# Neighbourhood attention in tiles of 8 by 16 grid cells with 384 keys each, instead of 2 by 64 cells with 512 or 640 keys

**Profiler page.** How to read it: one execution, slowest core, us unless ns; L and a number is a source line. 1 busy time by engine, 2 the same in 40 slices (tenths; PEclk the granted TensorE clock), 3 DMA queues, 4 the chain that set the end, 5 groups by cost and what they waited for, 6 DMA issues and landing times.

```text
span 3054.3 us, 38762 instructions
## 1 busy us (share of the span) xinstructions
PE 3001.5 (98%) x14552; PEld 2374.8 (78%) x14552; DVE 1968.5 (64%) x1900; ACT 1046.4 (34%) x1450; POOL 1394.9 (46%) x1100
## 2 busy tenths in 40 slices
PE   9999999998999999999999999999999999999998
PEld 7776668875878888888877777887678788888886
DVE  8989874435476777776656656121766766777764
ACT  3005773114243423322253534112652434323221
POOL 3433323330355667773323333333333556767760
PEclk9999999999999999999999999999999999999999
DMA  3111002130113423222212121422231224332331
GB/s 144 48 42 34 2 29 83 48 131 1 48 63 111 141 103 115 104 97 97 110 66 74 61 76 55 165 74 76 105 116 50 69 99 143 104 113 101 111 111 55
DMA packets 76917, 257.59 MB, mean 84 GB/s; under 512 B 7520, under 2 KB 8160, under 8 KB 74464
## 3 DMA queue, kind: packets, MB, share of 16 engines
q1 hardware_dynamic: 57696, 183.96, 17.9%
q10 hardware_dynamic: 19072, 71.60, 6.2%
HBM read 202.58 MB, written 52.95 MB: 84 GB/s over the span
## 4 chain that ended last, share of the span: by engine, by line
PE 85%; DVE 9%; ACT 2%; DMA 2%; issue 1%; POOL 1%; ACTq 0%; SPq 0%; DVEq 0%; POOLq 0%
PE psum L594 47%; PE psum L875 15%; PE psum L926 6%; PE psum L1100 3%; DVE cacc L1704 2%; PE psum L726 2%; PE psum L711 2%; PE psum L974 2%; PE psum L697 2%; DMA raw<-weights 1%; PE psum L1036 1%; PE psum L1050 1%; PE psum L1023 1%; DVE SX L1952 1%; PE psum L841 1%
## 5 line engine op out<-in xcount | busy, mean ns | idle before, releaser
L459 POOL TENSOR_TENSOR small<-par 128x1 f32<-128x1 f32 x168 | 44.8, 266 | 1137.2 <-PE psum L594 979.1
L594 PE MATMUL psum<-A_hi,w_hi 128*128 128x512 f32 x1536 | 481.7, 395 | 2.7 <-POOL w_lo L471 1.3
L594 PE MATMUL psum<-A_lo,w_hi 128*128 128x512 f32 x1536 | 473.3, 389 | 0.0
L594 PE MATMUL psum<-A_hi,w_lo 128*128 128x512 f32 x1536 | 472.9, 389 | 0.0
L465 POOL TENSOR_TENSOR w_lo<-raw,w_hi 128x1024 fp32r<-128x1024 f32 (+1 forms) x152 | 386.8, 2545 | 12.7
L594 PEld LDWEIGHTS psum<-A_hi,w_hi 128*128 128x128 f32 x1536 | 287.1, 188 | 72.8 <-issue 12.4
L594 PEld LDWEIGHTS psum<-A_hi,w_lo 128*128 128x128 f32 x1536 | 288.3, 188 | 60.3
L594 PEld LDWEIGHTS psum<-A_lo,w_hi 128*128 128x128 f32 x1536 | 288.3, 188 | 60.3
L594 PE MATMUL psum<-B_hi,w_hi 128*128 128x512 f32 x832 | 257.9, 391 | 1.1 <-DVE B_lo L2164 1.0
L594 PE MATMUL psum<-B_hi,w_lo 128*128 128x512 f32 x832 | 256.1, 389 | 0.0
L594 PE MATMUL psum<-B_lo,w_hi 128*128 128x512 f32 x768 | 236.6, 389 | 0.0
(11 more groups left out here) (338 smaller groups left out, 5626.0 us busy)
## 6 DMA issues: line engine op xcount, KB each, us to landing
raw<-weights SPq DMA_DIRECT2D x256, 512.0 KB, 3.3
hid<-TT ACTq DMA_DIRECT2D x60, 512.0 KB, 2.7
XSF<-hid SPq DMA_DIRECT2D x48, 512.0 KB, 5.1
gate_spill<-RU SPq DMA_DIRECT2D x16, 512.0 KB, 3.1
ULF<-hid SPq DMA_DIRECT2D x6, 1024.0 KB, 7.8
x_spill<-H ACTq DMA_DIRECT2D x1, 4096.0 KB, 11.1
R<-gate_spill ACTq DMA_DIRECT2D x8, 512.0 KB, 4.8
BE<-rel_bias ACTq DMA_DIRECT2D x8, 512.0 KB, 4.6
```

The costliest lines, as they stand in the source:

```text
L594: last = pe.matmul(PJ[s][:, c:c + step], w[:, s, k, :], b[:, k, c:c + step], start=(k == 0 and i == 0), stop=(k == kblocks - 1 and i == 2))
```

**Old kernel.**

- measured time, median of 3 runs: 3062.18 us (3059.52 to 3063.2)
- span of the profiled execution: 3054.3 us
- granted clock of TensorE, mean over the span: 0.999
- TensorE, busy in the span: 3001.5 us, 98%
- 2010 to 2121 us (projections): TensorE, VectorE, ScalarE, GpSimd busy: 111.00, 14.23, 16.79, 34.57 us
- 2121 to 2250 us (attention): the same: 124.72, 90.89, 82.60, 49.04 us
- 2250 to 2290 us (start of the output projection): the same: 39.75, 25.86, 17.40, 13.70 us
- bytes moved by DMA in these three stretches: 50, 83, 214 GB/s
- one exponential, 512 columns (ScalarE): 715 ns
- one load of a 512 KB bias tile, from issue to landing: 4.6 us
- one load of the saved input, 4096 KB, from issue to landing: 11.1 us

**Computes.**

```python
GRID_W, WIN_H_MAX, WIN_W, Q_BLOCK_W, KV_BLOCK_W, N_COL_BLOCKS = 64, 8, 16, 16, 32, 4

def neighbourhood_attention(q, k, v, rpb):
    rows = s // GRID_W                                    # 16
    row_start = np.clip(r - kh // 2, 0, rows - kh)        # kh = 8
    row_idx = row_start[:, None] + np.arange(kh)[None, :]
    col_start = np.clip(n * Q_BLOCK_W - WIN_W // 2, 0, GRID_W - KV_BLOCK_W)
    win_start = np.clip(qc - WIN_W // 2, 0, GRID_W - WIN_W)
    valid = (kc >= win_start[..., None]) & (kc < win_start[..., None] + WIN_W)
    ...
    scores = jnp.einsum('bhrnqd,bhrnikd->bhrnqik', q_blk, kg)
    scores = scores + bias[None]
    scores = jnp.where(valid[:, :, None, :], scores, -1e30)
    probs = jax.nn.softmax(scores, axis=(-2, -1))
    out = jnp.einsum('bhrnqik,bhrnikd->bhrnqd', probs, vg)

def second_block(x, ...):
    h = rms_norm(x, ln1_g[l])
    z = h @ w_in[l] + b_in[l]
    q, k, v, u, y_branch, g_att, g_rec = jnp.split(z, SPLITS, axis=-1)
    y_att = neighbourhood_attention(q, k, v, rpb[l]) @ w_att_o[l]
    ... # recurrent branch y_rec
    mixed = jax.nn.sigmoid(g_att) * y_att + jax.nn.sigmoid(g_rec) * y_rec
    x = x + mixed @ w_out[l]
    ... # feed-forward
```

**Modification.** A query tile becomes 8 grid rows by 16 columns, and its keys are 12 rows by 32 columns, read from K through a strided view: 384 keys for each of the 32 steps. The queries are stored tile by tile. V is copied into four sets of 32 columns before it is transposed, so that 16 tiles instead of 8 are transposed for each pair of heads, and ScalarE copies 2048 columns of PSUM instead of 1024. The bias comes from memory with all masks in it, in 8 loads of 1,179,648 bytes into three buffers, each load for 4 steps; the additions of masks on VectorE go away. Scores are now two tiles ahead, in two pairs of PSUM banks in turn; the transposed probabilities of head 0 are copied by ScalarE alone and those of head 1 by VectorE alone. The tiles' outputs are put back in token order as they are evacuated.

```diff
-NB_FIRST = [0, 0, 0, 1, 2, 3, 4, 4]
-NB_TILES = [4, 4, 5, 5, 5, 5, 4, 4]
-NB_ROWS = 10
-NB_HALF = 320
+NB_ROWS = 8
+NB_COLS = 16
+NB_BLOCKS = GRID_W // NB_COLS
+NB_FIRST = [0, 8, 24, 32]
+NB_FORM = [0, 1, 1, 2]
+NB_TILES = 3
+NB_W = P * NB_TILES
 PAIRS = 4 * TT
...
         Q, K = at("Q", o_b, [4, SEQ]), at("K", o_b + 16384, [4, SEQ])
+        V2 = at("V2", o_b + 32768, [4 * NB_BLOCKS, D_ATT])
         V, O = at("V", o_b + 32768, [TT, D_ATT]), at("O", o_b + 49152, [TT, D_ATT])
...
-        BE = [[at(f"BE{k}{i}", (o_t if k else o_h) + KIB4 * i, [16, GRID_W]) for i in range(2)] for k in range(2)]
-        BI = [[at(f"BI{k}{i}", o_h + (27392 if k else 8192) + 2560 * i, [NB_ROWS, GRID_W]) for i in range(2)]
-              for k in range(2)]
-        P2 = [[at(f"P2_{h}{i}", (o_h + 13312 + 5120 * i if i < 2 else o_a + 53248) + 2560 * h, [640]) for i in range(3)]
+        BM = [at(f"BM{i}", o_h + 9216 * i, [3, 2, NB_W]) for i in range(3)]
+        P2 = [[at(f"P2_{h}{i}", (o_a + 50176 + 3072 * i if i else o_h + 27648) + 1536 * h, [NB_W]) for i in range(3)]
               for h in range(2)]
-        PT2 = [[at("PT2_00", o_a + 58368, [5, P]), at("PT2_01", o_rstd, [5, P])],
-               [at("PT2_10", o_a + 60928, [5, P]), at("PT2_11", o_t + 2 * KIB4, [5, P])]]
+        VT = [T[2], at("VT1", o_h + 27648, [SEQ])]
+        PT2 = [[at(f"PT2_{h}{i}", o_a + 59392 + 3072 * i + 1536 * h, [NB_TILES, P]) for i in range(2)] for h in range(2)]
...
-        OL = at("OL", o_b + 49152, [4, SEQ], F32R)
+        OL = at("OL", o_b + 16384, [4, SEQ], F32R)
...
+        def by_block(t):
+
+            return t.rearrange("p (r n c) -> p n r c", n=NB_BLOCKS, c=NB_COLS)
+
+        def nb_bank(p, h):
+
+            at_col = HALF * (2 * (p % 2) + h)
+            return psum[:, at_col:at_col + NB_W]
...
                 pe.wait_ge(S["b2_done"], 3 * m + 1)
                 if m:
                     pe.wait_ge(S["v2_copied"], m)
-                for t in range(TT):
-                    last = pe.transpose(PX[:, P * t:P * t + P], T[2][:, P * t:P * t + P], ident[:])
+                for n in range(NB_BLOCKS):
+                    for g in range(4):
+                        tile, start = 4 * n + g, HALF * (n % 2) + P * g
+                        last = pe.transpose(PX[:, P * tile:P * tile + P], VT[n // 2][:, start:start + P], ident[:])
                 last.then_inc(S["v2_turned"], 1)
...
             def nb_scores(p):
 
                 m, t = p // TT, p % TT
+                half, n = t // NB_BLOCKS, t % NB_BLOCKS
                 if t == 0:
                     pe.wait_ge(S["b2_done"], 3 * m + 3)
-                if p == 0:
-                    pe.wait_ge(S["v2_copied"], 4)
+                if p < 2:
+                    pe.wait_ge(free[p], ROUNDS["qkv2"] + 6)
                 else:
-                    if p == 1:
-                        for s in range(2):
-                            pe.wait_ge(free[s], ROUNDS["qkv2"] + 6)
-                    pe.wait_ge(S["masked2"], 2 * p)
-                to = [PX[:, 0:SEQ], PX[:, 1024:2048]] if p == 0 else PJ
-                n = HALF if NB_TILES[t] == 4 else NB_HALF
-                for c in range(P * NB_TILES[t] // n):
-                    for h in range(2):
-                        rows, key = slice(DH * h, DH * h + DH), P * NB_FIRST[t] + n * c
-                        last = pe.matmul(to[h][:, HALF * c:HALF * c + n], Q[rows, m, P * t:P * t + P],
-                                         K[rows, m, key:key + n], start=True, stop=True)
+                    pe.wait_ge(S["masked2"], 2 * p - 2)
+                for h in range(2):
+                    rows = slice(DH * h, DH * h + DH)
+                    queries = Q[rows, m, P * t:P * t + P]
+                    keys = grid(K[rows, m, :])[:, 4 * half:4 * half + 12, NB_FIRST[n]:NB_FIRST[n] + 32]
+                    last = pe.matmul(nb_bank(p, h), queries, keys, start=True, stop=True)
                 last.then_inc(S["scores2"], 1)
...
+            def nb_turn(p, h):
+
                 pe.wait_ge(S["probs2"], 2 * p + h + 1)
-                if 2 * p + h:
-                    pe.wait_ge(S["copied_d" if side else "copied_a"], 2 * p + h)
-                for k in range(parts[side], parts[side + 1]):
-                    to = HALF * side + P * (k - parts[side])
-                    last = pe.transpose(PX[:, to:to + P], P2[h][p % 3][:, P * k:P * k + P], ident[:])
+                if p:
+                    pe.wait_ge(S["copied_d" if h else "copied_a"], p)
+                for k in range(NB_TILES):
+                    last = pe.transpose(PX[:, HALF * h + P * k:HALF * h + P * k + P], P2[h][p % 3][:, P * k:P * k + P], ident[:])
                 last.then_inc(S["probs_t2"], 1)
 
-            def nb_values(p, half):
+            def nb_values(p):
 
                 m, t = p // TT, p % TT
-                parts = nb_parts(t)
-                if half == 0:
-                    pe.wait_ge(S["copied_a"], 2 * p + 2)
-                    pe.wait_ge(S["copied_d"], 2 * p + 2)
-                    if m and t % 4 == 0:
-                        pe.wait_ge(S["attended2"], 2 * m - 1 + t // 4)
-                for k in range(parts[half], parts[half + 1]):
+                half, n = t // NB_BLOCKS, t % NB_BLOCKS
+                pe.wait_ge(S["copied_a"], p + 1)
+                pe.wait_ge(S["copied_d"], p + 1)
+                if m and n == 0:
+                    pe.wait_ge(S["attended2"], 2 * m - 1 + half)
+                for k in range(NB_TILES):
                     for h in range(2):
                         last = pe.matmul(PX[DH * h:DH * h + DH, 1024 + P * t:1024 + P * t + P],
-                                         V[:, NB_FIRST[t] + k, 2 * DH * m + DH * h:2 * DH * m + DH * h + DH],
-                                         PT2[h][p % 2][:, k, :], start=(k == 0), stop=(k == NB_TILES[t] - 1))
-                if half:
-                    last.then_inc(S["pv2"], 1)
+                                         V2[:, 4 * n + half + k, 2 * DH * m + DH * h:2 * DH * m + DH * h + DH],
+                                         PT2[h][p % 2][:, k, :], start=(k == 0), stop=(k == NB_TILES - 1))
+                last.then_inc(S["pv2"], 1)
...
             nb_scores(0)
             job(ROUNDS["qkv2"] + 5, 1, A, order=[4, 5, 6, 7])
 
+            nb_scores(1)
             for i in range(PAIRS + 2):
-                if i + 1 < PAIRS:
-                    nb_scores(i + 1)
-                for half in range(2):
-                    if 1 <= i <= PAIRS:
-                        nb_turn(i - 1, 2 * half)
-                        nb_turn(i - 1, 2 * half + 1)
-                    if i >= 2:
-                        nb_values(i - 2, half)
+                if i + 2 < PAIRS:
+                    nb_scores(i + 2)
+                if 1 <= i <= PAIRS:
+                    nb_turn(i - 1, 0)
+                    nb_turn(i - 1, 1)
+                if i >= 2:
+                    nb_values(i - 2)
...
-            def load_bias(m):
-                for h in range(2):
-                    dst = BE[m % 2][h][:].rearrange("p a b -> p (a b)")
-                    act.dma_start(dst, io["rel_bias"][2 * m + h]).then_inc(S[f"bias_in{m % 2}"], 16)
-
-            load_bias(0)
+
+            def load_bias(part):
+
+                dst = BM[part % 3][:].rearrange("p a b c -> p (a b c)")
+                act.dma_start(dst, io["rel_bias"][part]).then_inc(S[f"bias_in{part % 3}"], 16)
+
+            for part in range(3):
+                load_bias(part)
...
                 if g % 3 == 0:
-                    tallies["b2_done"](act.activation(T[2][:], T[g % 2][:], ACT.Identity, bias=pcol("b_in", m + B_V)))
+                    for n in range(NB_BLOCKS):
+                        window = grid(T[g % 2])[:, :, NB_FIRST[n]:NB_FIRST[n] + 32]
+                        done = tallies["b2_done"] if n == NB_BLOCKS - 1 else chain
+                        done(act.activation(VT[n // 2][:, half_of(n % 2)].rearrange("p (r c) -> p r c", c=32), window,
+                                            ACT.Identity, bias=pcol("b_in", m + B_V)))
                 elif g % 3 == 1:
-                    tallies["b2_done"](act.activation(Q[:, m, :], T[g % 2][:], ACT.Identity,
-                                                      bias=small[:, m + 72:m + 73], scale=DH ** -0.5))
+                    for half in range(2):
+                        done = tallies["b2_done"] if half else chain
+                        rows = Q[:, m, half_of(half)].rearrange("p (n r c) -> p n r c", n=NB_BLOCKS, c=NB_COLS)
+                        done(act.activation(rows, by_block(T[g % 2][:, half_of(half)]), ACT.Identity,
+                                            bias=small[:, m + 72:m + 73], scale=DH ** -0.5))
                     act.wait_ge(S["v2_turned"], m + 1)
-                    tallies["v2_copied"](act.activation(V[:, :, P * m:P * m + P],
-                                                        PX[:, 0:SEQ].rearrange("p (t c) -> p t c", c=P), ACT.Copy))
```

(186 more changed lines are left out.)

1 line of the change is left out of this document (removed).

**After the run.** Change in run time: -1.3%.

The changed kernel takes 3019.77 us (median of 4 runs, 3016.16 to 3021.17) against 3060.85 us for the kernel before in the same runs: ratio 0.9869, 95% interval 0.9857 to 0.9881, or 41 us less. The forecast was 3027 us, 3019 to 3037.

A forecast was written before the change was run, and what follows sets the result against it. The prediction took TensorE to bound the kernel where the change acts. Its terms, -40 us for the steps, +3.5 for V and +2 for waits, summed to about -35 us: 3027 us, between 3019 and 3037.

The forecast's parts named there:

- this bound: Attention stage: TensorE bounds the kernel where the change acts, its pieces one behind the other, while other engines have room.
- the step at 2.55 us: Attention steps on TensorE: 2.55 us a step instead of 3.80, 40 us less in 32 steps.
- Scores: Score matmuls in each attention step: about 1.0 ns a column, so 2 x 384 columns cost some 0.80 us.
- The forecast of 3.5 us for eight more transposed tiles per pair of heads: Transposing V on TensorE: eight more tiles for each pair of heads, 4 x 0.87 = 3.5 us more on the path.
- The doubled copies on ScalarE: ScalarE's extra copies at the transposing of V: hidden under the projections.
- Waits in the round through VectorE: Attention steps: transposing, masking, inverting and copying pass VectorE in order, 2.3 us, close to 2.55; 0 to 5 us allowed.
- The rival, that looking ahead doesn't hold: Attention steps: masks, exponentials, inverse, scaling stand in line, 166 us instead of 122, kernel about 3108 us; slower given 0.03.
- The bias loads: DMA during the attention steps: 9.4 MB in all, fitting under the steps at the rates seen.
- filling and draining: Start and end of the attention stage: changes by a microsecond or two at most.

**Why the prediction was right, and where its steps were off.**

**The main cause.** The attention stage went from 124.6 to 81.1 us because TensorE bounds it and a step of TensorE went from 3.80 to 2.457 us, 32 times: 43.0 of the 43.5 us. The prediction named this bound, and it held. With more work put on TensorE alone (scores of 512 columns, eight transposes and eight products in place of 384 columns, six and six), the step grew to 3.11 us, the stage to 99.9 us and the kernel took 3037.89 us, 18 us more than the change, though the other engines kept their smaller tiles. The forecast of 3027 us was 7 us too high; the measured 3019.77 us lies less than 1 us inside the lower end of its range (3019), for the reasons below.

**The step was made of two things, and the prediction saw one.** It priced a transposition at 0.14 us and a product at 0.135 to 0.147 us, by dividing a group by its count, and put the step at 2.55 us. The traces give 0.107 us for each and 0.17 us for each group of one kind. So the step fell for two reasons: fewer columns and instructions, and three groups where there were five. One step of before, with scores, then transposes and products twice in turn:

```profile
2189.41 1.06 PE psum L1023 x4
2190.47 0.59 PE psum L1036 x4
2191.06 0.59 PE psum L1050 x8
2191.65 0.59 PE psum L1036 x4
2192.24 0.59 PE psum L1050 x8
```

With the products and transposes of the changed kernel put back into alternating halves, and no instruction added, a step took 2.76 us, the stage 90.4 us and the kernel 3027.63 us. The merged groups are thus worth 0.30 us a step, 9.3 us of the stage and 8 us of the kernel's time. The other 3.80 - 2.76 = 1.04 us a step, 33 us in all, are the smaller work: by the prices above 0.64 us for six transposes and products fewer (18 to 12 on average), 0.32 us for fewer columns of scores (576 to 384 for each head on average), and some 0.08 us of waits in the step of before (four transposes of head 1 took 0.71 us in some steps, and 0.59 in others). This division by prices is an estimate.

The forecast came near because it divided groups of four to six and then priced groups of six: about one fixed part a group was in the price. That was luck, as the prediction counts no groups. Its prices make 0.80 + 0.84 + 0.88 = 2.52 us, not the 2.55 us that it went on with. The mis-sized step cost the forecast 32 x (2.55 - 2.457) = 3.0 us. Scores were mis-sized the other way, by the same kind of fault: at 1.0 ns a column with no fixed part 0.80 us were forecast, and 0.84 to 0.85 measured. 384, 512 and 640 columns for each head take 0.85, 1.06 and 1.28 us, that is 1.7 ns for a column of both heads and 0.21 us for the group.

**The smaller work would not have brought this alone.** The kernel before, with its old order and three key tiles for every query tile, took 3038.6 us: only about 21 us less than before. Its stage lasted 105.0 us. The 23.9 us above the changed kernel's 81.1 are: 9.6 us for the two extra groups (32 x 0.30); 9.4 us for a wait that comes with both heads being transposed into the same banks, as the second one waits for VectorE's copy of the first (a step took 3.05 us, and 2.757 with the halves in turn but banks of their own: 32 x 0.29; head 1's transposes took 0.77 us and head 0's 0.48); and 4.9 us of filling and of steps in which the mask additions on VectorE held up that copy, and through it TensorE (one such step lasted 3.87 us). The first part is measured by a run of its own; the other two are read from the trace, and no run separates them. The changed kernel transposes a head in one go, in 512 columns of PSUM of its own, which three key tiles fit and five would not. What the merged order would bring with the old tiles was not run. The prediction named none of this as a gain.

**V.** The forecast of 3.5 us for eight more transposed tiles per pair of heads was exact: 1.75 us instead of 0.87, four times on the chain. The doubled copies on ScalarE stayed hidden: the projections between two turnings take 32.69 us in both traces.

**Waits in the round through VectorE.** Forecast at 0 to 5 us, 2 in the sum; the steady steps have none. TensorE is busy in all 49.14 us of 20 steps, VectorE for 1.72 us and ScalarE for 1.92 us a step, and VectorE waits 20.4 us for transposes in the stage, some 0.64 us a step.

**The rival, that looking ahead doesn't hold** and every step takes some 5.2 us, was far off: with scores, masks and exponentials only one tile ahead the kernel took 3018.61 us, and the stage 81.4 us. The chain of one tile fits into two steps even of 2.46 us. (The rival's own sum comes to 3062 + 44 + 3.5 for V, 3110 us, and not 3108.) The bias loads cost nothing either: DMA moved 218 GB/s in the steady steps, and VectorE shows no wait for a bias.

The sum as measured: -43.0 for the steps, -0.5 for filling and draining, +3.5 for V, -40.0 us. The timed runs differ by 41 us (36 to 44 by their interval), and the forecast was 35. Of the 6 us between, 3 are the step's price and 2 the allowance for waits; the last one is within the noise.

**What stands behind the 0.17 us.** By the weight loads in the traces, each group uses another part of the array: scores 64 rows (64 x 128), transposes 128 x 128, products 64 columns (128 x 64). With the products put on all 128 columns, so that they had the shape of the transposes, the idle 0.17 us before their weight load disappeared, six products took 1.34 us and twelve 2.68, with no fixed part. The unchanged six transposes took 0.66 us behind such products, and 0.81 us behind scores or behind products on 64 columns. So the fixed part comes with the change of shape, and not with the change from transposes to products. The Trainium skill, "TensorEngine Tiling (Array Packing)", section "Tiling Modes" (key properties), says that changing the tiling mode, not just the tile, drains TensorE. The traces agree, with 0.17 us at a change between transposes and products on 64 columns. The transposes of V, in the same 128 x 128 shape as the projections before them, cost 1.75/16 = 0.109 us each with hardly a fixed share.

**What to carry to other kernels.**

Price a burst on TensorE by a fixed part and a part for each instruction, from bursts of two lengths; dividing one burst by its count hides what a different order would bring. Count the changes of tile shape in a loop, and choose tile sizes so that a whole head fits the stretch of PSUM kept for it and bursts of one shape can stand together. When the bounding engine gets a shorter step, look at what used to hide behind it: with the smaller tiles alone, the two extra groups, the shared banks and the additions on VectorE took back more than half of the gain (stage 105.0 us instead of 81.1, from 124.6).

**What was not expected of the hardware.**

- Alternating between transposes (128 x 128) and products on 64 columns costs 0.17 us at each change, here 7% of a step of 2.46 us. With products on 128 columns the same six transposes take 0.66 us instead of 0.81.
- A strided read of K (rows of 32 elements out of 64) costs TensorE nothing: 0.84 to 0.85 us for 2 x 384 columns with and without the stride.
